# Regrouping the opening of each attention head pair: 3+5 filling steps become 4+4, and two products become neighbours

## The edit

The opening has one filling step more ahead of the third maxima product and one fewer after the fourth, and the values' first transpositions come after the fourth product instead of between the third and the fourth. All work stays.

```diff
                     max_scores(p, 0)
                     max_scores(p, 1)
-                    fill(3)
+                    fill(4)
                     max_scores(p, 2)
+                    max_scores(p, 3)
                     turn_values(p, 0)
-                    max_scores(p, 3)
-                    fill(5)
+                    fill(4)
                     turn_max(p, 0)
```

## The computation

```python
# x (1, 1024, 1024) f32; 8 heads of width 64, 128-query blocks
h = rmsnorm(x, norm_w)
proj = h @ w_in                       # q, k, v, z, forget and gate logits
qh, kh = rmsnorm(q, qn_w), rmsnorm(k, kn_w)
c = cumsum(log_sigmoid(f_logit + f_bias))
def block(qb, cb, i):                 # one head, 128 queries
    s = qb @ kh.T * 64 ** -0.5 + cb[:, None] - c[None, :]
    s = where(key_pos <= q_pos, s, -inf)
    return softmax(s) @ vh
y_b = rmsnorm(o, on_w) * silu(z)
gates = sigmoid(gate_logit + gate_b)  # the "filling steps" compute these and y @ w_up
merged = g_a * (y_a @ w_up_gdn) + g_b * (y_b @ w_up_fox)
out = rmsnorm(x + merged @ w_out, final_norm_w)
```

## The kernel as it stood

| what | value |
|---|---|
| median of 3 runs | 942.23 us (941.62 to 942.93) |
| the profiled execution | 942.96 us, span 941.2 us |
| TensorE matmul busy | 924.7 us, 98% |
| VectorE busy | 610.6 us, 65% |
| ScalarE busy | 472.6 us, 50% |
| granted clock, mean | 1.0 |

### Profiler output for the unedited kernel

One profiled execution on the slowest core, in us unless ns is written; L12 is line 12 of the kernel. 1 busy time (PEld: TensorE's weight loads), 2 busy tenths in 40 slices (PEclk: granted clock), 3 DMA queues, 4 the chain that ended last, 5 costly groups with the idle time before them and its releaser, 6 DMA issues.

```text
span 941.2 us, 15988 instructions
## 1 busy us (share of the span) xinstructions
PE 924.7 (98%) x6413; PEld 703.7 (75%) x6413; DVE 610.6 (65%) x984; ACT 472.6 (50%) x846; POOL 19.8 (2%) x29
## 2 busy tenths in 40 slices
PE   7999999999999999999999999999999999999997
PEld 6778787888788876676766666666667888888886
DVE  7587568799999934454486786867863524247262
ACT  7556654632866625532656547466454543334132
POOL 1000002020000000000000000000000000000000
PEclk9999999999999999999999999999999999999999
DMA  7011451249323393322553325234124332223162
GB/s 251 24 49 45 113 166 45 69 170 209 92 91 112 113 262 87 102 75 90 135 187 92 112 101 169 90 111 126 34 69 167 93 98 66 79 112 112 24 207 83
DMA packets 114576, 104.35 MB, mean 111 GB/s; under 512 B 33144, under 2 KB 94720, under 8 KB 114120
## 3 DMA queue, kind: packets, MB, share of 16 engines
q1 hardware_dynamic: 103112, 80.53, 31.1%
q10 hardware_dynamic: 10240, 18.62, 5.4%
q0 software_dynamic: 1152, 4.19, 1.4%
HBM read 76.32 MB, written 27.00 MB: 110 GB/s over the span
## 4 chain that ended last, share of the span: by engine, by line
PE 45%; DVE 3%; ACT 1%; DMA 1%; issue 1%; SPq 0%; DVEq 0%; ACTq 0%
PE pj L2296 6%; PE pj L2298 5%; PE pj L2297 5%; PE pc L2429 4%; PE pa L2395 3%; PE pa L2364 1%; PE pj L2307 1%; PE pj L2309 1%; PE pj L2308 1%; PE pb L2455 1%; PE pj L2567 1%; PE pj L2566 1%; PE pj L2565 1%; PE pb L2444 1%; DVE pa L2028 1%; PE pa L2399 1%
## 5 line engine op out<-in xcount | busy, mean ns | idle before, releaser
L147 PE MATMUL pj<-h_hi,w_hi 128*128 128x512 f32 x504 | 203.8, 404 | 0.5 <-DVE w_lo L135 0.5
L148 PE MATMUL pj<-h_lo,w_hi 128*128 128x512 f32 x504 | 196.9, 391 | 0.0
L149 PE MATMUL pj<-h_hi,w_lo 128*128 128x512 f32 x504 | 196.6, 390 | 0.0
L147 PEld LDWEIGHTS pj<-h_hi,w_hi 128*128 128x128 f32 x504 | 94.5, 188 | 23.9 <-issue 1.1
L149 PEld LDWEIGHTS pj<-h_hi,w_lo 128*128 128x128 f32 x504 | 94.6, 188 | 20.4
L148 PEld LDWEIGHTS pj<-h_lo,w_hi 128*128 128x128 f32 x504 | 94.7, 188 | 17.9 <-issue 0.2
L2296 PE MATMUL pj<-h_hi,w_hi 128*128 128x512 f32 x248 | 101.4, 409 | 0.3 <-PEq L327 0.3
L2297 PE MATMUL pj<-h_lo,w_hi 128*128 128x512 f32 x248 | 96.9, 391 | 0.0
L2298 PE MATMUL pj<-h_hi,w_lo 128*128 128x512 f32 x248 | 96.8, 390 | 0.0
L2296 PEld LDWEIGHTS pj<-h_hi,w_hi 128*128 128x128 f32 x248 | 46.5, 188 | 19.6 <-issue 10.1
L601 ACT ACTIVATE xc<-pj 128x512 f32<-128x512 f32 x39 | 23.3, 597 | 72.4 <-PE pj L149 71.8
(11 more groups left out here) (377 smaller groups left out, 1869.5 us busy)
## 6 DMA issues: line engine op xcount, KB each, us to landing
w_raw<-in_w_in SPq DMA_DIRECT2D x48, 512.0 KB, 4.4
fox_scratch<-xc ACTq DMA_DIRECT2D x39, 256.0 KB, 2.7
qkv<-in_x SPq DMA_DIRECT2D x8, 512.0 KB, 5.8
fa<-rows_scratch POOLq DMA_DIRECT2D x8, 512.0 KB, 4.8
rv<-fr_scratch SPq DMA_DIRECT2D x16, 256.0 KB, 3.9
ma<-m_scratch SPq DMA_DIRECT2D x8, 512.0 KB, 3.9
rv<-in_w_out SPq DMA_DIRECT2D x8, 512.0 KB, 3.8
w_raw<-in_x SPq DMA_DIRECT2D x8, 512.0 KB, 4.4
```

The source lines that it names most:

```text
L147: nc.tensor.matmul(o, w_hi[:, slot, k], h_hi[:, k, cols], start=(k == 0), stop=False)
L148: nc.tensor.matmul(o, w_hi[:, slot, k], h_lo[:, k, cols], start=False, stop=False)
L149: last = nc.tensor.matmul(o, w_lo[:, slot, k], h_hi[:, k, cols], start=False, stop=(k == KT - 1))
```

## A guess before measuring

It took TensorE, busy 98% of the span, as the bound, meeting VectorE at each opening's end. Delays of +0.3, +0.68, +0.49 and +0.49, together about +2.0 us, gave 944.1 us, 80% range 942.2 to 945.3.

## Timing with the edit

New time over old: 1.0023, so close to no change.

The changed kernel takes 944.30 us (median of 15 runs, 943.31 to 945.91), the kernel before 942.11 us (15 runs beside it, 941.13 to 943.61). The ratio is 1.0023, 95% interval 1.0016 to 1.0030: about 2.2 us slower.

What follows compares the result with a forecast made beforehand.

Steps and rivals of the forecast that it cites:

- the saved turns: TensorE's turns between full and half-row products: an estimated 0.2 us saved per opening, but lost in the wait for the spread.
- VectorE idles about 0.68 us: Before the third piece: the product comes one filling step later, and everything on VectorE up to the spread is that late.
- Without a gap: Openings of pairs 1 to 3 before the change: VectorE runs through, taking up the third piece 0.49 us after its product starts.
- The fourth product is early enough either way: Fourth maxima product of each opening: it comes early enough with the old or the new order; no size given.
- The sum at the spread's reader: Delay of the product reading the spread: +0.3, +0.68, +0.49 and +0.49 us in pairs 0 to 3, together about +2.0 us.
- Nothing given back later: After the product that reads the spread: none of the about +2.0 us is recovered, as TensorE has no other slack.
- The way to the other side: VectorE recovers its gap behind the spread or later waits absorb it; saved turns of 0.2 to 0.4 us remain: about 941.2 us.

## Review

### Why the prediction was right

The terms, in short. Each of the four pairs of heads begins with an opening: TensorE forms rough scores in pieces (maxima products), VectorE takes the extrema of each piece, TensorE turns them (the turn), VectorE spreads them over a tile (the spread), and a TensorE product reads that tile (the reader). Filling steps are three TensorE products each for another part of the layer, put in between. The low part is a VectorE operation between the fourth piece and the spread. The stretch is the time from the first opening to the end of the span, 466.92 us before the change and 468.86 after.

The time and the main mechanism came as forecast. One step missed (that nothing changes behind the reader), one term was half its size (the saved turns), and that the total came so near is in part luck.

The main cause: one filling step more ahead of the third maxima product leaves VectorE idle for about 0.7 us in pairs 1 to 3 (it takes up the third piece 0.67 to 0.72 us later than before), and VectorE's chain behind it (third and fourth piece, low part, spread) is what TensorE waits for at the end of the opening. With the filling steps alone moved (4+4 instead of 3+5) and the old order kept, the kernel took 944.81 us beside 942.58, and the stretch from the first opening to the end was 2.01 us longer; with both parts of the change it was 1.94 us longer. With five steps ahead instead of three it was 4.63 us longer.

Point by point:

- **VectorE idles about 0.68 us, and nothing behind it shortens its chain.** Held for the start: its work on the third piece came 0.72, 0.67 and 0.70 us later in pairs 1 to 3. The spread came 0.71, 0.57 and 0.60 us later; in pairs 2 and 3 the spread started 1.14 us behind the low part's start instead of 1.24, so a tenth came back. There VectorE had 0.1 us to spare before: the spread stood 0.42 to 0.43 us behind the start of TensorE's turn (7.61 to 8.04 us behind the opening's start in pair 2). It stood 0.42 us behind it as well when the order alone was changed, which put the turn 0.06 to 0.11 us later in these pairs. After the change it is 0.90 us behind, so VectorE's chain alone sets it now.
- **"Without a gap" before the change** was a little too strict: VectorE lost 0.16 us there already. An addition of 0.60 us (start to next start) put in its way, with TensorE's program untouched, made the third piece late by 0.44 us only (pair 2) and the stretch 1.47 us longer.
- **The fourth product is early enough either way.** Held: it starts 3.65 us behind the opening's start in pair 2 both before and after, and VectorE comes to it at 4.84 us before and at 5.51 after.
- **The sum at the spread's reader, +0.3, +0.68, +0.49 and +0.49, 1.96 us.** Measured +0.19, +0.72, +0.39 and +0.41, 1.71 us. Pair 0 was set too high by 0.11 us and pairs 2 and 3 by 0.18 together, and pair 1 too low by 0.04.
- **Nothing given back later, as TensorE has no other slack.** This step missed both ways. TensorE meets VectorE a second time right behind the reader, at the next maxima product, which waits until VectorE has read the score banks: from the reader to it, it took 0.42 us more over the four pairs (in pair 2 1.40 us instead of 1.22, with a wait of 0.18 us that wasn't there). In every other kernel with a late VectorE (filling steps alone moved, five steps ahead, an extra addition on VectorE) this distance is 1.40 us in pair 2 too; where VectorE isn't late it is 1.22 to 1.23. Then about 0.2 us was given back before the end. The balance, 0.23 us more, brought the total to 1.94 us, near the 2.0 that were forecast. That it came so near is luck in part: the readers were over-estimated by 0.25 us, and the later 0.23 us had no term.
- **The saved turns, estimated at 0.2 us an opening.** This term was mis-sized, and the prediction named no row for it: from the third product to the first filling step behind it took 1.39 us before (598.98 to 600.37) and takes 1.01 us now (598.92 to 599.93), 0.38 us saved. That they are lost in the wait was right: the kernel with the filling steps moved and no turn saved has its spread's readers at the same times, within 0.02 us. The Trainium skill, TensorEngine Tiling (Array Packing), section Key Properties, says that a change of tiling mode drains TensorE. These rows agree in kind: two half-row products follow each other in 0.28 us, while with full-row transpositions between them it was 0.96 us (598.98 to 599.94), part of which is the transpositions' own time.
- **The way to the other side** (later waits absorb the gap, the turns remain as a gain) did not happen: when the order alone was changed and VectorE was not held up, the saved turn went into the fourth product's wait for VectorE's read of the second piece, the readers came 0.62 and 0.59 us later in all, and the kernel took 943.82 and 943.26 us in two trials beside 942.58 and 942.61, no gain in either.

That the place of the loss is the wait for VectorE at the spread and right behind it was shown by shortening VectorE's work ahead of it by about 1.05 us in pairs 1 to 3 of the changed kernel: its late third product stayed, and 1.68 us of the stretch came back (a little more than its share, as pair 1 became faster than before the change). The kernel took 943.21 us beside 942.61.

### What to carry to other kernels

When TensorE is 98% busy, its order still decides when another engine gets its next piece: before moving filler work ahead of a product, follow who reads that product, whether this engine has any idle time up to the point where TensorE waits for it, and add the delay there. Then look for the next place where TensorE waits for the same engine: here it took 0.42 us more, for which the sum had no term. Time saved on TensorE ahead of such a wait bought nothing here: 0.38 us an opening went into it. And where two profiled spans hide a difference that the medians show, count from an instruction behind the common part: here 1.64 us of the common part covered 1.94 us of effect.

### What the runs showed of the hardware that was not expected

- Two half-row products (64 rows, two heads side by side) with 384 and 512 columns follow each other 0.28 us apart; set apart by four transpositions the distance was 0.96 us, though behind the four transpositions the next full-row product starts 0.41 us after them (599.52 to 599.93 after the change).
- The same load of row norms, issued at the same distance from the opening within 0.3 us, took 5.3 to 5.4 us from issue to the instruction that uses it in the profiles before and after, and 7.2 us in both profiles of the kernel with the order alone changed. It cost about 1.0 to 1.3 us at the end of that pair. The two transfers issued behind it took longer too, 5.6 to 5.7 us from issue to landing instead of 3.6 to 3.8, and 7.1 instead of 5.4 (before and after the change). In these two profiles alone an instruction fetch (one packet, 0.02 MB) falls between the load's issue and its use, 46 us behind the opening's start; in the six others it comes at 38 to 41 us, before the load is issued at 42 to 43 us. A collision of the two would fit, but no run tests it.
- Time ahead of the first opening, with the same instructions in the same order, varied by 2.2 us between profiled executions (start of the first opening at 472.64 to 474.85 us) at a granted clock of 0.998 to 1.0, while the same kernel's openings, profiled twice, repeated within 0.03 us.
